# Moving six weight blocks into spare on-chip rooms, and gathering the first experts from partial top-k results

## The chip, the cores and the metric

The kernel runs on the 8 cores of one Trainium2 chip. Each core computes 64 of the 512 tokens by itself; nothing is exchanged between cores. The metric is device time in microseconds (us) of the slowest core. Each core has TensorE (PE, matrix products), VectorE (DVE), ScalarE (ACT), GpSimd (POOL), SyncE (SP, which here only issues transfers), and 16 DMA engines that bring data from HBM into the on-chip memory.

## The reference

One transformer block in float32 on 512 tokens of width 1024. Cut to what matters here:

```python
ya = diff_attention(qa, ka, va, rel_bias, lam)          # 4 heads, two maps each
yb = causal_attention(qb, kb, vb)                       # 8 latent heads: 128 "nope" + 64 "rope" columns
merged = g[:, :, 0] * (ya @ da_proj) + g[:, :, 1] * (yb @ mla_proj)
x = x + merged @ w_out
h2 = rms_norm(x, ffn_norm)
# peer: 8 heads, two halves of 128 keys each
q = (h2 @ w_query).reshape(b, s, 8, 2, 128)
scores = einsum('bshcp,hcnp->bshcn', q, sub_keys)
s1, i1 = top_k(scores[..., 0, :], 16); s2, i2 = top_k(scores[..., 1, :], 16)
cand = s1[..., :, None] + s2[..., None, :]              # 256 sums
top, pos = top_k(cand, 16); eidx = i1 * 128 + i2 at pos
gate = softmax(top)
x = x + sum over heads and 16 picks of gate * gelu(h2 . u_table[eidx]) * v_table[eidx]
```

Each token needs 8 x 16 = 128 rows of two tables of 16384 rows; a row of both tables together is 8 KB.

## The kernel before

A core keeps its 64 tokens twice on the 128 partitions (token, and half of the heads or columns), so many products are pairs of 64-column matmuls: group g = 0 writes partitions 0 to 63 of a bank of PE's accumulator memory, g = 1 partitions 64 to 127. `halves` is the helper for products with weights (L399 in before), always in the order g = 0, g = 1.

**Weights.** SP issues all weight transfers from one program, in the order of the list `STREAM`. Most are blocks of 2 MB that go round a ring of four rooms (`ring`, `RING = 4`); a block's transfer waits until the block four places ahead of it has been used (`used`). The last eight are `da0, da1, out0, out1, query0 .. query3`. Three things lie aside of the ring: `uv`, the keys and `mla0`.

**Attention.** After the key projections come the scores: tiles 0 to 3 are the differential heads (L461, a pair of matmuls each), tiles 4 to 7 the latent heads, for which `scores` adds a nope product (L466) and a rope product (L467) for each g. DVE scales each tile and takes its maximum (`logits_of`, L1064 to L1068), ACT takes exponentials, PE turns them (L481, L482) and multiplies (L620 and after). Then follow, on PE in one fixed order, the value products, `mla0`, `mla1`, `da0`, `da1`, `out0`, `out1`, and `query0` to `query3` (all L399), each query followed by `key_scores` (L721, L734).

**Routing.** There are four rounds; a round serves two heads (one on either half of the partitions) and yields 16 *units*. A unit is one pick for all 128 rows: `route(k)` on DVE takes the top 16 of both halves (L1268 to L1276), the top 16 of the 256 sums (`cand_row`), and turns places into expert numbers `chosen` (L1298 to L1308), then waits for ACT's exponential and makes the gates (L1312 to L1316).

**Units.** POOL gathers each unit (128 rows of 8 KB, 1 MB) with an indirect transfer (L385). `DEEP = 8` units are in flight, in the ring's four rooms; unit i waits until unit i - 8 has been summed. DVE multiplies a unit's first half with h2 (L1328), ACT takes gelu and scales a diagonal (L1013, L781), PE adds the second half (L771). In before, DVE does `route(0)`, then at unit 0 `route(1)`, at unit 8 `route(2)`, at unit 22 `route(3)`.

## Time and profile before

| what | value |
|---|---|
| median of 3 runs | 456.48 us (454.45 to 456.53) |
| profiled execution, its own time | 455.7 us |
| span of the slowest core (core 3) in it | 453.8 us |
| span of the fastest core (core 6) in it | 444.2 us |
| busy share: PE, DVE, ACT, POOL | 75%, 47%, 32%, 19% |
| moved by DMA | 125.06 MB, mean 276 GB/s |
| chain that ended last | PE 40%, DMA 38%, DVE 9%, POOL 7% |

The profile is one execution on the slowest core. The span runs from a core's first to its last instruction; the run's own time has 1.9 us around it. A row of the chain names what released each step, followed back from the end. Times in rows are us from the start of the core's span, durations marked mean are ns.

### The profile page before, as it was taken

How to read it: one execution, taken by the hardware profiler on the slowest of the kernel's cores; microseconds unless marked ns; L12 is line 12 of the kernel's file. 1: busy time of each engine (PE TensorE's matmuls, PEld its weight loads, DVE VectorE, ACT ScalarE, POOL GpSimd, SP SyncE). 2: the span in 40 equal slices, each digit the busy share in tenths (PEclk: the TensorE clock that was granted, in tenths of full speed). 3: DMA queues.
4: the chain of work that ended last, by engine and by line, in shares of the span. 5: the costliest groups of instructions: out<-in, count | busy, mean ns of one | idle time of the engine just before them, and what ended most of it. 6: DMA issues, size and time to landing. Idle time of an engine off the chain costs nothing.

```text
span 453.8 us, 4355 instructions; the slowest of 8 cores (444.2 to 453.8 us)
## 1 busy us (share of the span) xinstructions
PE 340.1 (75%) x1550; PEld 161.4 (36%) x1550; DVE 211.5 (47%) x439; ACT 145.7 (32%) x330; POOL 84.2 (19%) x89
## 2 busy tenths in 40 slices
PE   0699899999999999999788462756176666565664
PEld 0366676777455358565445110100010101001010
DVE  1943433331868650022159739733974343343343
ACT  2541552443559333150121423321332212122121
POOL 1991000000000000000005241332133322332200
PEclk9999999999999999999899565565565555565556
DMA  7999976746691922499995999999999999999992
GB/s 169 267 340 326 288 278 148 282 127 256 186 336 56 337 105 91 186 302 300 315 355 170 297 326 341 333 343 316 349 332 341 332 334 335 342 335 330 336 368 111
DMA packets 15384, 125.06 MB, mean 276 GB/s; under 512 B 1759, under 2 KB 1887, under 8 KB 3716
## 3 DMA queue, kind: packets, MB, share of 16 engines
q0 software_dynamic: 9504, 68.16, 44.6%
q1 hardware_dynamic: 5420, 55.39, 37.1%
q10 hardware_dynamic: 440, 1.24, 1.0%
q8 instruction: 12, 0.20, 0.2%
q14 instruction: 8, 0.07, 0.1%
HBM read 124.52 MB, written 0.27 MB: 275 GB/s over the span
## 4 chain that ended last, share of the span: by engine, by line
PE 40%; DMA 38%; DVE 9%; POOL 7%; issue 3%; ACT 2%; another core or an unknown queue 0%; SPq 0%; POOLq 0%; ACTq 0%
DMA ring<-in_experts,chosen 30%; PE wide_bank L399 10%; PE wide_bank L421 9%; DMA ring<-in_w 7%; PE wide_bank L771 4%; PE wide_bank L620 3%; PE wide_bank L428 3%; DVE region_c L1328 2%; POOL ring L385 2%; POOL x_sum L368 2%; POOL x_sq L366 2%; DMA ring<-in_xT 2%; PE wide_bank L467 2%; PE wide_bank L466 2%; PE wide_bank L445 2%
## 5 line engine op out<-in xcount | busy, mean ns | idle before, releaser
L771 PE MATMUL wide_bank<-ring,region_c 128*64 128x512 f32 x256 | 113.5, 1003 | 83.5 <-ACT region_c L781 83.5
L385 POOL DMA_INDIRECT ring<-in_experts,chosen x64 | 60.2, 941 | 332.0 <-DVE chosen L1308 205.1
L1328 DVE CUSTOM_DVE_ANT_0 region_c<-ring,wide_bank 128x1024 f32<-128x1024 f32 x64 | 78.1, 1221 | 92.0 <-DMA ring<-in_experts,chosen 90.2
L771 PEld LDWEIGHTS wide_bank<-ring,region_c 128*64 128x64 f32 x256 | 19.5, 195 | 176.2 <-ACT region_c L781 171.4
L421 PE MATMUL wide_bank<-x_part,w_part 128*128 128x512 f32 x264 | 66.5, 404 | 17.4 <-DVE x_part L1103 15.4
L1013 ACT ACTIVATE region_b<-region_b,small 128x1 f32<-128x1 f32 x64 | 18.8, 294 | 136.0 <-DVE region_b L1328 136.0
L421 PEld LDWEIGHTS wide_bank<-x_part,w_part 128*128 128x128 f32 x264 | 49.0, 191 | 33.1 <-issue 15.3
L1029 DVE TENSOR_TENSOR w_part<-ring,w_part 128x1024 fp32r<-128x1024 f32 x11 | 15.6, 1421 | 45.2 <-ACT w_part L781 45.0
L399 PE MATMUL wide_bank<-ring,region_b 128*64 128x256 f32 x256 | 32.0, 404 | 3.6 <-DMA ring<-in_w 3.5
L399 PEld LDWEIGHTS wide_bank<-ring,region_b 128*64 128x64 f32 x256 | 18.7, 145 | 14.9 <-DMA ring<-in_w 3.9
L399 PE MATMUL wide_bank<-ring,hoT 128*64 128x256 f32 x192 | 21.9, 381 | 0.0
L809 ACT ACTIVATE squares<-wide_bank 128x512 f32<-128x512 f32 x18 | 10.7, 592 | 28.5 <-PE wide_bank L421 23.2
L781 ACT ACTIVATE w_part<-ring 128x1024 fp32r<-128x1024 f32 x11 | 11.6, 1058 | 20.1 <-DMA ring<-in_w 20.1
L399 PEld LDWEIGHTS wide_bank<-ring,hoT 128*64 128x64 f32 x192 | 13.5, 137 | 8.7 <-issue 2.6
L620 PE MATMUL wide_bank<-weightT,ring 128*128 128x256 f32 x64 | 14.5, 379 | 0.0
L428 PE MATMUL wide_bank<-ckv_part,uk_part 128*128 128x512 f32 x48 | 12.7, 407 | 0.0
L1103 DVE SCALAR_TENSOR_TENSOR x_part<-ring,consts,x_part 128x512 fp32r<-128x512 f32 x8 | 11.7, 1536 | 1.7 <-ACT x_part L781 1.7
L620 PEld LDWEIGHTS wide_bank<-weightT,ring 128*128 128x128 f32 x64 | 11.9, 190 | 1.4
L1232 DVE TENSOR_TENSOR logits<-wide_bank,rtotal 128x512 f32<-128x512 f32 x1 | 0.7, 692 | 24.8 <-PE wide_bank L645 24.8
L781 ACT ACTIVATE region_c<-squares,region_b 128x64 f32<-128x64 f32 x32 | 11.1, 348 | 1.0
L781 ACT ACTIVATE region_c<-late_eyes,region_b 128x64 f32<-128x64 f32 x32 | 11.1, 348 | 1.0
L399 PE MATMUL wide_bank<-ring,logits 128*64 128x256 f32 x96 | 10.8, 381 | 0.0
(234 smaller groups left out, 362.6 us busy)
## 6 DMA issues: line engine op xcount, KB each, us to landing
ring<-in_w SPq DMA_DIRECT2D x18, 2048.0 KB, 15.2
ring<-in_w SPq DMA_DIRECT2D x2, 1536.0 KB, 8.2
ring<-in_w SPq DMA_DIRECT2D x2, 1152.0 KB, 6.8
ring<-in_w SPq DMA_DIRECT2D x4, 512.0 KB, 13.2
ring<-in_xT SPq DMA_DIRECT2D x4, 512.0 KB, 11.1
ring<-in_xtok SPq DMA_DIRECT2D x1, 2048.0 KB, 10.9
region_a<-in_w SPq DMA_DIRECT2D x1, 2048.0 KB, 8.3
bias<-by_distance POOLq DMA_DIRECT2D x2, 512.0 KB, 19.3
```

What stands on the lines that cost most here:

```text
L385: nc.gpsimd.indirect_dma_start(pair_rows(i % DEEP), None, dram["experts"][:, :], bass.IndirectOffsetOnAxis(ap=chosen[:, i:i + 1], axis=0)) ...
L399: ins = mm(dest[g * OWN:(g + 1) * OWN, col:col + width], left(c, g), right[:, c, g * width:(g + 1) * width], start=(first and c == order[0 ...
L421: last = mm(dest, w_part[k % 2][a][:, c * P:(c + 1) * P], x_part[b][:, c, :], start=(c == 0 and n == 0), stop=(c == DC - 1 and n == 2))
L428: last = mm(dest, uk_part[a][:, c, col:col + P], ckv_part[b][c], start=(c == 0 and n == 0), stop=(c == RC - 1 and n == 2))
L620: last = mm(dest[:, k * 256:(k + 1) * 256], x_tok[:, b, c * P:(c + 1) * P], weightT[:, b, :], start=(b == 0), stop=(b == TB - 1))
L771: last = mm(bank[7][g * OWN:(g + 1) * OWN, :], weighted_eye[:, i % DIAGS, :], expert_rows(1, i % DEEP)[:, g * HALF:(g + 1) * HALF], start= ...
L781: return nc.scalar.activation(dest, source, ACT.Copy, scale=scale)
L809: nc.scalar.activation(squares[:, n % 4, :], source, ACT.Square).then_inc(k_sq, 1)
L1013: nc.scalar.activation(gelu[:, i:i + 1], dots[:, i:i + 1], ACT.Gelu, scale=small[:, 6:7]).then_inc(gelued, 1)
L1029: v.tensor_tensor(w_part[k % 2][1][:], key_weights(k), w_part[k % 2][0][:].bitcast(F32), ALU.subtract).then_inc(w_lo, 1)
L1103: v.scalar_tensor_tensor(x_part[1][:, c, :], ring[0][:, c * T:(c + 1) * T], gain(G_ATTN + c), x_part[0][:, c, :].bitcast(F32), ALU.mult, A ...
L1328: v.tensor_tensor_reduce(product, expert_rows(0, i % DEEP), h2_rows, 1.0, 0.0, ALU.mult, ALU.add, dots[:, i:i + 1]).then_inc(dotted, 1)
```

## The change

Six blocks get another room or another moment, three groups of waits change with that, and the routing of round 0 is cut in pieces.

1. `out1`, `query1`, `query2` and `query3` leave the ring for rooms made of tiles that are dead by then (`room_a` .. `room_e`, `region_c`). `STREAM` now ends in `da0, da1, out0, query0`. SP issues `out1` after `mla0` once all scores have their maxima, `query2` right behind `da0`, and `query1` and `query3` right behind `query0`.
2. Gathers go to the rooms of `da0`, `da1`, `out0`, `query0`; the first eight no longer wait for the query products.
3. Unit 0 is gathered as soon as the best of either half is known (its sum is the best of all 256), units 1 to 7 when the first eight places are, 8 to 15 with the rest.
4. `route(1)` is done before unit 0's product; the gates leave `route` and are made after the products of units 0, 3, 11 and 25.
5. In `scores`, both nope products are issued, then both rope products.

```diff
-ROUTED_AT = {0: 1, 8: 2, 22: 3}
+ROUTED_AT = {8: 2, 22: 3}
+GATED_AT = {0: 0, 3: 1, 11: 2, 25: 3}
...
-          + [(f"{n}{s}", DC * T) for n in ("da", "out") for s in range(2)]
-          + [(f"query{s}", DC * T) for s in range(4)])
-ASIDE = [("uv", RC * D), ("mla0", DC * T)]
+          + [(name, DC * T) for name in ("da0", "da1", "out0", "query0")])
+ASIDE = [("uv", RC * D), ("mla0", DC * T), ("out1", DC * T)] + [(f"query{s}", DC * T) for s in range(1, 4)]
...
+    out1 = chunks_of(region_c[:, 4 * T:9 * T], 5) + chunks_of(room_d[:, 0:3 * T], 3)
+    query_late = [chunks_of(room_a[:], 6) + chunks_of(room_c[:], 2), chunks_of(room_e[:]), chunks_of(room_b[:])]
...
+                    sp.wait_ge(maxed, TILES)
+                    out1_dram = dram["w"][len(STREAM) + 2]
+                    sp.dma_start(region_c[:, 4 * T:9 * T], out1_dram[:, 0:5 * T]).then_inc(out1_in, 16)
+                    sp.dma_start(room_d[:, 0:3 * T], out1_dram[:, 5 * T:]).then_inc(out1_in, 16)
+                elif name == "da0":
+                    sp.dma_start(room_e[:], dram["w"][len(STREAM) + 4][:, :]).then_inc(query_in[1], 16)
+            sp.wait_ge(yb_mm, 1)
+            query1_dram = dram["w"][len(STREAM) + 3]
+            sp.dma_start(room_a[:], query1_dram[:, 0:6 * T]).then_inc(query_in[0], 16)
+            sp.dma_start(room_c[:], query1_dram[:, 6 * T:]).then_inc(query_in[0], 16)
+            sp.dma_start(room_b[:], dram["w"][len(STREAM) + 5][:, :]).then_inc(query_in[2], 16)
...
-                if i % TOPK == 0:
-                    pool.wait_ge(numbered, i // TOPK + 1)
-                if i < DEEP:
-                    pool.wait_ge(pq_mm, i // 2 + 1)
-                else:
+                if i == 0:
+                    pool.wait_ge(best_numbered, 1)
+                elif i == 1 or i == TOPK // 2 or (i % TOPK == 0 and i):
+                    pool.wait_ge(numbered, 1 if i == 1 else i // TOPK + 2)
+                if i >= DEEP:
                     pool.wait_ge(summed, i - DEEP + 1)
...
-                for g in range(2):
-                    part = dest[g * OWN:(g + 1) * OWN, :]
-                    own = slice(g * OWN, (g + 1) * OWN)
-                    if a < DA_TILES:
+                parts = [(dest[g * OWN:(g + 1) * OWN, :], slice(g * OWN, (g + 1) * OWN)) for g in range(2)]
...
+                    for g, (part, own) in enumerate(parts):
                         mm(part, qnT[:, j, own], kn[:, 2 * j + g, :], start=True, stop=False)
-                        last = mm(part, qrT[:, j, own], kr_gained[:], start=False, stop=True)
+                    for part, own in parts:
+                        last = mm(part, qrT[:, j, own], kr_gained, start=False, stop=True)
...
-                if k == 1:
-                    pick_exps(0)
+            pick_exps(0)
+            pick_exps(1)
...
+                    top16(*found, range(2))
+                    chain(v.tensor_copy(top_f[:, 0:2, 0:1], top_i[:, 0:2, 0:1]))
+                    v.scalar_tensor_tensor(chosen[:, 0:1], top_f[:, 0, 0:1], float(KEYS), top_f[:, 1, 0:1], ALU.mult,
+                                           ALU.add).then_inc(best_numbered, 1)
+                    top16(*found, range(2, 5))
...
+                    top16(*found, range(2))
+                    numbers_of(k, 0, TOPK // 2)
+                    top16(*found, range(2, 5))
...
             route(0)
+            route(1)
             dve.wait_ge(h2_spread, 1)
...
+                if i in GATED_AT:
+                    gates_of(GATED_AT[i])
```

The new `numbers_of(k, a, b)` holds the seven instructions that turned all 16 places into numbers, on places a to b only; `gates_of(k)` holds the gate instructions that stood at the end of `route`.

On PE, the place of two latent score tiles (4 and 5), behind the last `key_sums`. `region_a` holds the nope keys, `kr_gained` (in the changed kernel a part of `room_d`) the rope keys. Before:

```order
L466 MATMUL wide_bank<-region_a,qnT 64x512
L467 MATMUL wide_bank<-kr_gained,qrT 64x512
L466 MATMUL wide_bank<-region_a,qnT 64x512
L467 MATMUL wide_bank<-kr_gained,qrT 64x512
L466 MATMUL wide_bank<-region_a,qnT 64x512
```

and of the change:

```order
69 L494 MATMUL wide_bank<-region_a,qnT 64x512 x2
70 L496 MATMUL wide_bank<-room_d,room_e 64x512 x2
71 L494 MATMUL wide_bank<-region_a,qnT 64x512 x2
72 L496 MATMUL wide_bank<-room_d,room_e 64x512 x2
73 L510 MATMUL wide_bank<-diag,logits 128x128 x8
```

The same eight matmuls now stand as neighbours that write different halves of the partitions.

On SP, the last transfers and what each waits for. Before:

```order
24 L348 DMA region_a<-in_w 128x4096 [waits scored]
25 L338 DMA ring<-in_w 128x4096 [waits g_mm]
26 L338 DMA ring<-in_w 128x4096 [waits va_mm] x2
27 L338 DMA ring<-in_w 128x4096 [waits mla_mm]
28 L338 DMA ring<-in_w 128x4096 [waits da_mm] x2
29 L338 DMA ring<-in_w 128x4096 [waits out_mm] x2
```

and of the change:

```order
24 L363 DMA region_a<-in_w 128x4096 [waits scored]
25 L367 DMA region_c<-in_w 128x2560 [waits maxed]
26 L368 DMA room_d<-in_w 128x1536
27 L353 DMA ring<-in_w 128x4096 [waits g_mm]
28 L371 DMA room_e<-in_w 128x4096
29 L353 DMA ring<-in_w 128x4096 [waits va_mm] x2
30 L353 DMA ring<-in_w 128x4096 [waits mla_mm]
31 L375 DMA room_a<-in_w 128x3072 [waits yb_mm]
32 L376 DMA room_c<-in_w 128x1024
33 L377 DMA room_b<-in_w 128x4096
```

Rows 25 and 26 are `out1`, 28 is `query2`, 29 is `da1` and `out0`, 30 is `query0`, 31 and 32 are `query1`, 33 is `query3`: no transfer waits for `da_mm` or `out_mm` any more.

On DVE, the start of `route(0)` in the change (in before all of the top 16 of both, with the numbers behind):

```order
141 L1299 MAX_INDEX top_i<-top,wide_bank 128x8
142 L1340 CAST top_f<-top_i 128x2 [waits dve_inner]
143 L1341 SCALAR_TENSOR_TENSOR chosen<-top_f 128x1 [waits dve_inner]
144 L1301 MATCH_REPLACE region_a<-top,wide_bank 128x128 x2
```

and further on

```order
152 L1299 MAX_INDEX pos<-best,region_a 128x8 [waits dve_inner]
153 L1313 TENSOR_SCALAR half_i<-pos 128x8 [waits dve_inner]
154 L1314 TENSOR_SCALAR half_i<-pos 128x8
155 L1315 CAST half_f<-half_i 128x2x8 [waits dve_inner]
156 L1316 TENSOR_TENSOR region_c<-half_f,consts 128x2x128 [waits dve_inner]
157 L1318 TENSOR_TENSOR region_c<-region_c,top_f 128x2x128 [waits dve_inner]
158 L1320 TENSOR_REDUCE region_b<-region_c 128x2x8 [waits dve_inner]
159 L1323 SCALAR_TENSOR_TENSOR chosen<-region_b 128x7 [waits dve_inner]
160 L1301 MATCH_REPLACE region_a<-best,region_a 128x256
```

The number of unit 0 and those of units 1 to 7 are each written ahead of the rest of the search.

## Rows read from the trace of the kernel before

**Rows 1.** Spans and granted clock of cores 3 and 6

```profile
core 3: 453.8 us, clock 0.791
...
core 6: 444.2 us, clock 0.801
```

**Rows 2.** Core 3 by stretch: busy us (instructions) per engine, PE clock, DMA share, GB/s

```profile
205.00:240.00 35.00, 29.16 (x240) 17.29 (x237) 11.61 (x44) 5.25 (x17) 0.00 (x0) 0.95 0.95 313
224.00:228.00 4.00, 4.00 (x22) 2.18 (x20) 0.00 (x0) 0.24 (x1) 0.00 (x0) 0.61 1.01 328
240.00:244.00 4.00, 3.11 (x28) 1.69 (x24) 3.79 (x11) 0.75 (x2) 1.96 (x2) 0.99 0.01 4
260.00:320.00 60.00, 33.57 (x84) 6.34 (x82) 34.96 (x88) 16.53 (x44) 19.66 (x21) 0.57 0.99 332
```

**Rows 3.** Timeline of PE, core 3, around the score tiles: start, duration

```profile
137.48 1.08 PE L461 MATMUL wide_bank<-region_b,qaT 128*64 128x512 f32 x4
...
146.22 1.02 PE L466 MATMUL wide_bank<-region_a,qnT 128*64 128x512 f32 x2
147.17 1.07 PE L467 MATMUL wide_bank<-kr_gained,qrT 64*64 64x512 f32 x2
...
149.17 1.07 PE L467 MATMUL wide_bank<-kr_gained,qrT 64*64 64x512 f32 x2
...
165.18 0.66 PE L482 MATMUL wide_bank<-consts,logits 128*128 128x128 f32 x4
```

**Rows 4.** Who waited for whom: total us, times, longest

```profile
DVE logits L1064 <- PE wide_bank L467: 5.5, 3, 3.1
```

**Rows 5.** Timeline of DVE, core 3: the scaling of score tile 4

```profile
151.19 0.75 DVE L1064 SCALAR_TENSOR_TENSOR logits<-wide_bank,factor,region_c 128x512 f32<-128x512 f32 x1
```

**Rows 6.** DMA issues from 207 to 210 us (query0): KB, us to landing

```profile
ring<-in_w SPq DMA_DIRECT2D x1, 2048.0 KB, 15.2
```

**Rows 7.** Timeline of PE, core 3, out and query products

```profile
214.11 0.44 PE L671 MATMUL wide_bank<-consts,region_b 128*128 128x128 f32 x2
215.33 5.40 PE L399 MATMUL wide_bank<-ring,region_b 128*64 128x256 f32 x48 [0.78 <-DMA ring<-in_w]
...
223.78 3.58 PE L399 MATMUL wide_bank<-ring,region_b 128*64 128x256 f32 x16 [2.68 <-DMA ring<-in_w]
...
231.76 0.66 PE L734 MATMUL wide_bank<-region_c,region_a 128*64 128x128 f32 x8 [0.47 <-ACT region_a L781]
```

**Rows 8.** Timeline of PE, core 6, the same products

```profile
211.28 0.44 PE L671 MATMUL wide_bank<-consts,region_b 128*128 128x128 f32 x2
...
224.33 0.66 PE L734 MATMUL wide_bank<-region_c,region_a 128*64 128x128 f32 x8 [0.47 <-ACT region_a L781]
```

**Rows 9.** Timeline of DVE, core 3, route(0)

```profile
232.46 0.50 DVE L1268 MAX8 top<-wide_bank 128x8 f32<-128x128 f32 x2 [3.11 <-PE wide_bank L734]
...
233.34 0.29 DVE L1270 FIND_INDEX8 top_i<-top,wide_bank 128x8 uint32<-128x128 f32 x1
...
236.59 0.42 DVE L1270 FIND_INDEX8 pos<-best,region_a 128x8 uint32<-128x256 f32 x1
...
238.65 0.17 DVE L1298 TENSOR_SCALAR half_i<-pos 128x16 uint32<-128x16 uint32 x1
...
241.32 0.17 DVE L1308 SCALAR_TENSOR_TENSOR chosen<-region_b 128x16 uint32<-128x16 f32 x1
```

**Rows 10.** Timeline of POOL: gathers of units 0, 7 and 8

```profile
241.77 1.03 POOL L385 DMA_INDIRECT ring<-in_experts,chosen  x1 [205.10 <-DVE chosen L1308]
...
252.37 0.93 POOL L385 DMA_INDIRECT ring<-in_experts,chosen  x1 [0.27 <-issue]
260.30 0.94 POOL L385 DMA_INDIRECT ring<-in_experts,chosen  x1 [7.00 <-PE wide_bank L771]
```

**Rows 11.** Chain that ended last, core 3: start, us, what (its last transfer)

```profile
427.98 18.80 DMA ring<-in_experts,chosen
```

**Rows 12.** Timeline of DVE, core 3: first gate instruction of route(1)

```profile
254.24 0.17 DVE L1312 TENSOR_REDUCE gate_sum<-region_b 128x1 f32<-128x16 f32 x1 [2.02 <-ACT region_b L999]
```

More of the change, by code:

```diff
@@ L304, in nth @@
         return NORMS.index(norm) + 1
[L308 removed]
+    small_guess = {"own": [inv_k[:, 5, k * OWN:(k + 1) * OWN] for k in range(2)], "all": [rinv, inv_k[:, 6, :]]}
     at = 0
@@ L399, in halves @@
                         ins = mm(dest[g * OWN:(g + 1) * OWN, col:col + width], left(c, g),
-                                 right[:, c, g * width:(g + 1) * width], start=(first and c == order[0]),
+                                 right[c][:, g * width:(g + 1) * width], start=(first and c == order[0]),
                                  stop=(last and c == order[-1]))
@@ L696, in out_project @@
             def out_project(s, order, **ends):
-                return halves(bank[2 + s], turned_own(mergedT), slot(f"out{s}", DC), order, **ends)
+                return halves(bank[2 + s], turned_own(mergedT), out1 if s else slot("out0", DC), order, **ends)
             pe.wait_ge(mT_out, 1)
```

163 lines of the change are left out of this document (93 added, 70 removed).

## The prediction, on record before the changed kernel ran

> **What bounds the kernel now.** I read the spans of the cores first, then the stretches, then the chain back from the end.
>
> The chain ends in DMA: the last link of any size is a gather that lands at 427.98 + 18.80 = 446.8 us [rows 11]. The stretches say why: from 260 us on, DMA is at a share of 0.99 and 332 GB/s while no compute engine is near full [rows 2]. A unit is 128 rows of 8 KB, 1.049 MB, so it costs 1.049 / 332 = 3.16 us, and 64 of them 202.2 us. Counted back from 446.8, the flow of data starts at 244.6, which is 2.8 us behind the first gather issued at 241.77 [rows 10]. So the second half of the kernel is one long transfer with a fixed length, and its start is set by the number of the first expert. Ahead of it, DMA is idle: 0.01 and 4 GB/s from 240 to 244 [rows 2]. Nothing is in the way but the chain that makes the number: PE through attention, out and query products, then route(0) on DVE, 9.3 us from its first MAX at 232.46 to the gather [rows 9, 10].
>
> The reader should also see that PE waits for weights in that chain: 0.78 us for out1 and 2.68 us for query0 [rows 7], which landed 15.2 us after its issue [rows 6]. Core 6, which ends 9.6 us earlier [rows 1], runs the same products without either wait [rows 8].
>
> **Part 1: the order in `scores`.** This is the least visible part of the diff. In before, a tile of the latent heads is four matmuls (two records each) which follow each other at 1.0 us: nope at 146.22, rope at 147.17, and the second rope at 149.17, 4.0 us a tile [rows 3]. A tile of the other heads is a pair g = 0, g = 1, four records, in 1.0 us [rows 3]: neighbours that write different halves run side by side. In before no two neighbours of a latent tile do that usefully, since each waits in line with the one of its own half. In the change both nope products are neighbours and so are both rope products, so a tile should take 2.0 us. No row shows a rope pair (64 rows of PE instead of 128) side by side. Bounds: if only the nope pair gains, a tile takes 3.0 us and four tiles give 4.0; if both gain, 8.0. If none, 0, for which nothing in the rows speaks. The nearest row is the pair of the other heads, so I take 8.0.
>
> The Trainium skill, page "TensorEngine Tiling (Array Packing)", section Key Properties, says that different tiles of the array can load and multiply in parallel, and that a change of tiling mode drains the engine. By it the rope pair, which is a mode of its own, would run in parallel too, and two drains a tile would go as well; that is the 8.0. No row shows the 64-row pair.
>
> Is the 8.0 on the path? DVE stood waiting for the rope product three times, 5.5 us in all [rows 4], so PE leads. Tile 6 needs tile 4's scaling, done at 151.19 + 0.75 = 151.94 [rows 5]; in the change PE would come to it after two tiles and 2 us of turning, at 146.2 + 6.0 = 152.2, so it just fits. From there PE's fixed order runs on from 165.18 [rows 3] without a long wait, all of it 8.0 earlier.
>
> **Part 2: the rooms.** out1 leaves before da0, in the quiet time of DMA. From da0 on, the queue holds da0, query2, da1, out0, query0, query1, query3: 14.7 MB. At the 313 GB/s of the stretch 205 to 240 [rows 2], one block takes 6.7 us. With part 1, da0 starts at about 175; query0 is fifth and would be through at 208.5, or about 4 later if the blocks behind it share with it, as query0's own 15.2 us now suggest. PE is free for it at 223.78 - 2.68 = 221.1 now [rows 7], so at 212.3 once the 8.0 and out1's 0.78 are gone; 208.5 fits, and 4 later just fits. So query0 should be there, and out1 surely. What that gives is read off core 6: from the turn at 211.28 to the key scores at 224.33 is 13.05 us there, and 214.11 to 231.76 = 17.65 us on core 3 [rows 7, 8]. The difference of 4.6 is the two waits and a slow query0 product: 3.58 us, at a clock of 0.61 in 224 to 228 [rows 2, 7], right behind the wait. I take the 4.6 whole; bounds 0 (query0 late again) to 4.6. The queue's last block is through at 175 + 7 x 6.7 = 222, ahead of the gathers.
>
> **Part 3: numbers earlier.** Key scores come at 231.76 - 12.6 = 219.2, the first MAX at 219.9. Unit 0 needs only the two MAX and two FIND (to 233.63, 1.2 us) and two small instructions of 0.2: it leaves at about 221.9. Units 1 to 7 need: to the end of the FIND at 237.01 (4.55 us after the MAX), plus 0.4 for the two new instructions, plus `numbers_of` on eight places. On 16 it takes 238.65 to 241.49 = 2.84 us [rows 9]; three of its instructions halve in width, I take 1.9 (bounds 1.4 and 2.84), and 0.3 to POOL. Sum 7.15 against 9.3 now: 2.15 earlier. Besides, unit 0's 3.16 us of data then already moved, in idle time.
>
> **Part 4: what is added.** Splitting adds some 1.6 us to route(0), DVE work hidden as long as eight units are in flight. The wait to look at is unit 8's, for unit 0's sum. Now it is issued 260.30 - 232.46 = 27.8 us after the first MAX [rows 9, 10]. The change adds 1.6 and removes the 2.02 us wait for the exponential [rows 12] and one set of gates: at most 27.4 behind 219.9, so 247.3. The data of units 1 to 7 flow from about 229.9 for 22.1 us, to 252.0, and a gather must be issued 2.8 us ahead: 249.2. About 2 us of slack; POOL itself issues eight gathers in 10.6 us [rows 10], faster than they land. Gates after units 3, 11 and 25, and the other rooms, cost DVE and PE the same instructions as before, under cover of DMA.
>
> **Sum.** 8.0 + 4.6 + 2.15 + 3.16 = 17.9 us. Check by the flow: units 1 to 63 leave at 219.9 + 7.15 = 227.1, flow from 229.9 for 63 x 3.16 = 199.1, to 429.0, against 446.8. The profiled execution took 455.7 us, so 437.8; the median of the runs is 456.48, 0.8 above it, so **438.6 us**.
>
> **Rivals.**
> - *Half a pair.* The rope pair stays serial: 4.0 us less gain, 442.6. For it: no row of such a pair; against: its records look like the nope ones. 0.11.
> - *query0 late.* query1 and query3 are issued with it and share its transfer, and the wait and the low clock stay: 438.6 + 4.6 = 443.2. For it: the 15.2 us of now, with one or two behind it [rows 6]; against: the 4 us of room. 0.12. The Trainium skill, page "DMA: Bandwidth & Descriptors", section "Queues, rings and completion order", says that each engine consumes a queue's descriptors in ring order, by which the later blocks would hardly delay it; the 15.2 us are more than such an order gives.
> - *The eight run dry.* Unit 8 comes later than 249.2; each us late is a us at the end. If DVE's and ACT's steps miss by 5, 442. For it: only 2 us of slack; against: the estimate took every step at its present length. 0.08.
> - *Slower.* query3 is now the very last block, and ACT takes the exponentials of round 0 only behind round 3's scores; without them no gate, no sum of unit 0, no unit 8. From the landing of query3 to unit 8 there are some 14 us, so it costs nothing until 235 and a us for each us after; it makes the kernel slower than before only beyond 253, 31 us behind its due time of 222. 0.03.
> - *No change.* Each gain is eaten by another wait ahead of route(0), for instance tile 6 on DVE together with query0: 454 to 458. 0.03.
>
> The forecast (434 to 441.5) gets 0.63. The range of 8 in 10 takes in the half pair and the late query0, alone but not together (447): 434 to 446. A measurement of this kernel can tell 0.5%, 2.3 us, from no change. Faster by more: 0.63 + 0.11 + 0.12 + 0.08 = 0.94; within: 0.03; slower: 0.03.
>
> **What would show it.** Latent tiles at 2.0 us of PE each, and the first L649 product (L620 before) near 158; no wait of PE for `ring` or the rooms between 200 and 215, clock 1.0 there; first gather near 222, the second near 227; POOL's unit 8 before 249; DMA at 0.99 from 231 to the end, last landing near 429. It would be wrong if the gathers flowed slower than 332 GB/s, or if the cores that are ahead now gained and the slowest did not.

## The result: 443.0 us against 456.5

| | before | after |
|---|---|---|
| median of 4 runs each | 456.5 us (454.45 to 457.26) | 443.0 us (442.15 to 443.58) |
| profiled execution | 455.7 us | 442.15 us |
| slowest core in it | 3, span 453.8 us | 7, span 440.3 us |

The ratio is 0.971, with a 95% interval of 0.9674 to 0.9745: 13.5 us faster. Forecast were 438.6 us, that is 17.9 us faster, and a range of 434 to 446.

The spans and granted clocks of the cores come first, because the slowest core is another one now:

```profile
core 2: 432.4 us, clock 0.804
core 3: 435.9 us, clock 0.798
core 4: 440.2 us, clock 0.791
...
core 7: 440.3 us, clock 0.790
```

Core 3, from which the forecast was worked out, went from 453.8 [rows 1] to 435.9 us, which is the 17.9 us of the forecast, but by luck: 1.8 us of it is that its first latent tile came at 144.46 instead of 146.22, ahead of anything that the change touches, and its way from there missed the forecast by as much. The time of a kernel is that of its slowest core, though, and cores 4 and 7 gained less. So the profile after has to be read on core 7, against the rows of core 3 before. First the latent score tiles, in the timeline of PE:

```profile
149.02 1.03 PE L494 MATMUL wide_bank<-region_a,qnT 128*64 128x512 f32 x4
149.97 1.08 PE L496 MATMUL wide_bank<-room_d,room_e 64*64 64x512 f32 x4
150.98 1.08 PE L494 MATMUL wide_bank<-region_a,qnT 128*64 128x512 f32 x4
151.99 1.08 PE L496 MATMUL wide_bank<-room_d,room_e 64*64 64x512 f32 x4
...
160.52 1.25 PE L649 MATMUL wide_bank<-room_e,ring 128*128 128x256 f32 x5
```

Both pairs now stand as one line of four records and 1.0 us each, the rope pair (64 rows of PE) just as the nope pair; in [rows 3] each line held two records. From the first latent tile to the first L649 product it is 11.5 us, on each of the eight cores; before it was 19.46 us (146.22 to 165.68 on core 3). That is 7.96 us, against 8.0 forecast. But the first latent tile is at 149.02 here, and was at 146.22 on core 3 before: 2.8 us are lost ahead of anything that the change touches. The first row of this table by stretch shows by what; its columns are those of [rows 2] (busy time and instructions of each engine, PE's granted clock, DMA share, GB/s):

```profile
20.00:145.00 125.00, 123.60 (x623) 81.19 (x624) 56.78 (x93) 57.86 (x110) 14.31 (x11) 0.95 0.73 242
...
190.00:210.00 20.00, 20.00 (x164) 12.35 (x162) 3.69 (x9) 6.40 (x14) 0.00 (x0) 0.90 0.96 332
...
224.00:228.00 4.00, 3.61 (x30) 2.06 (x32) 2.73 (x16) 0.34 (x1) 1.03 (x1) 1.00 0.00 0
...
260.00:320.00 60.00, 27.72 (x68) 5.22 (x70) 42.62 (x114) 17.21 (x44) 15.91 (x17) 0.58 0.99 341
```

The granted clock was 0.95 from 20 to 145 us on core 7. DMA has nothing to do from 224 to 228 us, so the weights are all there before the first gather. The same stretch of core 3 of this execution, and of core 3 before:

```profile
20.00:145.00 125.00, 123.39 (x651) 81.60 (x651) 60.91 (x103) 62.44 (x118) 14.52 (x11) 1.00 0.73 242
```

```profile
20.00:145.00 125.00, 121.76 (x642) 81.04 (x643) 59.53 (x98) 60.47 (x115) 14.45 (x11) 1.00 0.73 243
190.00:210.00 20.00, 20.00 (x198) 13.60 (x196) 4.10 (x9) 6.00 (x13) 0.00 (x0) 1.00 0.80 262
```

The second row of either table is the surprise. From 190 to 210 us PE was granted 0.90 on core 7 now, with DMA at a share of 0.96, where it was granted 1.00 with DMA at 0.80 before. All eight cores have 0.87 to 0.90 there. Shorter stretches show that this is no level but a mean. Core 7, then core 3:

```profile
55.00:60.00 5.00, 5.00 (x34) 2.60 (x34) 2.52 (x4) 2.89 (x5) 0.00 (x0) 0.81 0.94 333
190.00:192.00 2.00, 2.00 (x16) 1.18 (x14) 0.69 (x1) 0.00 (x0) 0.00 (x0) 0.81 0.96 320
194.00:198.00 4.00, 4.00 (x38) 2.50 (x36) 1.18 (x4) 3.65 (x9) 0.00 (x0) 1.00 1.01 315
...
204.00:206.00 2.00, 2.00 (x18) 1.28 (x16) 0.85 (x2) 0.00 (x0) 0.00 (x0) 0.81 1.05 393
```

```profile
55.00:60.00 5.00, 5.00 (x42) 3.17 (x39) 3.11 (x5) 2.58 (x5) 0.00 (x0) 1.00 0.97 350
190.00:196.00 6.00, 6.00 (x56) 3.81 (x54) 1.16 (x2) 4.05 (x6) 0.00 (x0) 1.00 0.97 328
198.00:208.00 10.00, 10.00 (x74) 5.74 (x72) 1.69 (x4) 0.77 (x2) 0.00 (x0) 0.81 1.00 351
```

The clock goes down to 0.81 and back to 1.00 while PE is busy all the time, once for 10 us or more, once for a few. On core 7 it does so at 55 us too, long before anything that the change touches, and cores 4 to 7 do it together, core 6 at a DMA share of 0.66:

```profile
55.00:60.00 5.00, 5.00 (x37) 3.27 (x34) 3.72 (x5) 1.76 (x4) 0.00 (x0) 0.81 0.66 238
```

What it costs is seen in PE's timeline on the products of `da`, `out` and the queries:

```profile
197.40 10.74 PE L428 MATMUL wide_bank<-ring,logits 128*64 128x256 f32 x88
...
218.04 1.95 PE L428 MATMUL wide_bank<-ring,region_b 128*64 128x256 f32 x16 [0.56 <-ACT region_b L810]
...
224.39 0.66 PE L763 MATMUL wide_bank<-region_c,region_a 128*64 128x128 f32 x8 [0.47 <-ACT region_a L810]
```

The query0 product at 218.04 waits 0.56 us for ACT and for no transfer, and nor does any product of out1: the two waits of [rows 7] are gone. Yet from the first L649 product to the first MAX it is 64.6 us, where it was 66.8 on core 3 and 62.2 on core 6 before. In the mean of the eight cores it did not move: 64.7 before, 64.6 now. The 88 records of 197.40 take 10.74 us here and 9.72 on core 7 of the rerun `e6_after_again` below. Then the gathers. DVE has its first MAX at 225.09:

```profile
225.09 0.50 DVE L1297 MAX8 top<-wide_bank 128x8 f32<-128x128 f32 x2 [3.11 <-PE wide_bank L763]
```

```profile
226.93 1.03 POOL L414 DMA_INDIRECT ring<-in_experts,chosen  x1 [188.23 <-DVE chosen L1341]
232.25 0.98 POOL L414 DMA_INDIRECT ring<-in_experts,chosen  x1 [4.28 <-DVE chosen L1323]
...
239.60 0.93 POOL L414 DMA_INDIRECT ring<-in_experts,chosen  x1 [0.27 <-issue]
250.71 0.94 POOL L414 DMA_INDIRECT ring<-in_experts,chosen  x1 [10.17 <-PE wide_bank L800]
```

Unit 0 leaves 1.84 us behind the MAX (forecast 2.0), units 1 to 7 at 7.15 us (forecast 7.15), unit 8 at 25.6 (forecast at most 27.4). The chain from the end shows the last transfer:

```profile
413.11 20.18 DMA ring<-in_experts,chosen
...
437.12 0.69 DVE region_b L1385
```

It lands at 433.29, against 446.78 [rows 11]: 13.5 us earlier, as the whole kernel.

With four marks (the first latent tile, the first L649 product, the first MAX, DVE's last instruction) the whole difference is told in four terms:

| term | before, core 3 | after, core 7 | moved | forecast |
|---|---|---|---|---|
| start to first latent tile | 146.22 | 149.02 | +2.8 | 0 |
| to first L649 product | 19.46 | 11.50 | -8.0 | -8.0 |
| to first MAX | 66.8 | 64.6 | -2.2 | -4.6 |
| to the end | 218.2 | 212.0 | -6.2 | -5.3 |
| sum | 450.7 | 437.1 | -13.5 | -17.9 |

The mean of the last term over the eight cores went from 216.8 to 211.4, by 5.4. Below, "the way to the MAX" is the third term and "the way to the end" the fourth.

### The profile page after: what moved, and what is told of

Read it like the earlier page. It is cut to its first block, busy times and chain, and to the rows that moved or that the text cites. A ratio compares the mean times of both kernels' runs of the same rounds, so it can differ in the third digit from the quotient of the medians.

```text
span 440.3 us, 4366 instructions; the slowest of 8 cores (432.4 to 440.3 us)
## 1 busy us (share of the span) xinstructions
PE 335.2 (76%) x1550; PEld 162.6 (37%) x1550; DVE 212.4 (48%) x448; ACT 145.3 (33%) x330; POOL 84.1 (19%) x89
## 4 chain that ended last, share of the span: by engine, by line
PE 48%; DMA 33%; DVE 11%; ACT 2%; issue 2%; POOL 2%; SPq 0%; POOLq 0%; ACTq 0%
DMA ring<-in_experts,chosen 31%; PE wide_bank L428 14%; PE wide_bank L450 13%; PE wide_bank L800 4%; PE wide_bank L649 3%; PE wide_bank L457 3%; DVE x_part L1132 3%; DVE region_c L1380 2%; POOL ring L414 2%; DMA ring<-in_xT 2%; PE wide_bank L474 2%; PE wide_bank L657 2%; PE wide_bank L496 1%; PE wide_bank L510 1%; PE wide_bank L494 1%
## 5 line engine op out<-in xcount | busy, mean ns | idle before, releaser
L450 PE MATMUL wide_bank<-x_part,w_part 128*128 128x512 f32 x264 | 69.2, 417 | 15.0 <-DVE x_part L1132 14.8
L450 PEld LDWEIGHTS wide_bank<-x_part,w_part 128*128 128x128 f32 x264 | 51.1, 199 | 31.5 <-issue 15.5
L428 PE MATMUL wide_bank<-ring,hoT 128*64 128x256 f32 x192 | 23.4, 400 | 0.0
L838 ACT ACTIVATE room_a<-wide_bank 128x512 f32<-128x512 f32 x18 | 10.7, 593 | 31.4 <-PE wide_bank L450 25.4
L428 PE MATMUL wide_bank<-ring,region_b 128*64 128x256 f32 x128 | 16.0, 396 | 0.7 <-ACT region_b L810 0.6
L649 PE MATMUL wide_bank<-room_e,ring 128*128 128x256 f32 x64 | 14.5, 379 | 0.0
L649 PEld LDWEIGHTS wide_bank<-room_e,ring 128*128 128x128 f32 x64 | 11.8, 190 | 1.4
L810 ACT ACTIVATE region_c<-room_a,region_b 128x64 f32<-128x64 f32 x32 | 11.1, 348 | 2.6 <-DVE room_a L1367 1.6
L428 PEld LDWEIGHTS wide_bank<-ring,region_b 128*64 128x64 f32 x128 | 9.3, 141 | 6.0 <-issue 1.7
L810 ACT ACTIVATE region_c<-room_e,region_b 128x64 f32<-128x64 f32 x32 | 11.1, 348 | 1.1
## 6 DMA issues: line engine op xcount, KB each, us to landing
ring<-in_w SPq DMA_DIRECT2D x4, 512.0 KB, 13.5
```

The lines of the kernel that those rows point to most:

```text
L428: ins = mm(dest[g * OWN:(g + 1) * OWN, col:col + width], left(c, g), right[c][:, g * width:(g + 1) * width], start=(first and c == order[0 ...
L450: last = mm(dest, w_part[k % 2][a][:, c * P:(c + 1) * P], x_part[b][:, c, :], start=(c == 0 and n == 0), stop=(c == DC - 1 and n == 2))
L649: last = mm(dest[:, k * 256:(k + 1) * 256], x_tok[b][:, c * P:(c + 1) * P], weightT[:, b, :], start=(b == 0), stop=(b == TB - 1))
L810: return nc.scalar.activation(dest, source, ACT.Copy, scale=scale)
L838: nc.scalar.activation(squares[:, n % 4, :], source, ACT.Square).then_inc(k_sq, 1)
```

## The experiments

The kernels ran in three groups of four, each group on one chip and beside the kernel before on that chip (451.43, 454.37 and 451.85 us). Differences in us are taken within a group. The changed kernel itself was not in the first group, so there it can be compared only by its ratio to the kernel before (0.967 to 0.971 in its three measurements).

**First group: which part brings what, and does the full queue lower the clock?** `e1_old_scores` is the changed kernel with the old order of score matmuls:

```diff
                     for g, (part, own) in enumerate(parts):
                         mm(part, qnT[:, j, own], kn[:, 2 * j + g, :], start=True, stop=False)
-                    for part, own in parts:
                         last = mm(part, qrT[:, j, own], kr_gained, start=False, stop=True)
```

> The changed kernel with the old order in the latent score tiles (nope, rope, nope, rope). Theory: the order alone is worth 8.0 us, all of it on the path (four tiles at 4.0 instead of 2.0 us of PE); the time is 443.0 + 8.0 = 451.0, and from the first latent score to the first product with weightT a core takes 19.5 us instead of 11.5. Rival: the products after the tiles are held by DVE or by weights anyway, so that the time stays within 2 us of 443.

Measured: 449.96 us, ratio 0.9939 (0.9903 to 0.9976), so only 1.5 us faster than the kernel before. The first latent tile to the first L649 product is 19.46 us again on every core, so the 8.0 are the order's. More was lost to the clock: on cores 0 and 1, and only there, the way to the MAX is 68.6 and 68.2 us, and 62.2 on the other six. Core 0 by stretch:

```profile
190.00:210.00 20.00, 20.00 (x170) 12.83 (x168) 3.26 (x7) 6.01 (x13) 0.00 (x0) 0.83 0.94 319
210.00:225.00 15.00, 14.44 (x106) 8.28 (x104) 3.38 (x8) 2.00 (x7) 0.00 (x0) 0.81 0.99 335
```

Two executions in which the clock of cores 0 and 1 was not low took 445.3 and 445.5 us.

`e2_scores_only` is the kernel before with the new order alone (the reverse edit):

> The kernel before with nothing but the new order in the latent score tiles. Theory: every wait of SP for a room of the ring comes 8.0 us earlier too, so the whole 8.0 arrive at the end: 456.5 - 8.0 = 448.5. DMA in 190 to 210 stays at a share of about 0.8 to 0.9, and if DMA load is what lowered PE's clock there in the changed kernel (0.88 to 0.90), the clock stays near 1.00 here. Rival: PE now catches up with the ring's weights, more waits appear at out1 and query0, and the gain is under 5 us: 451.5 or more.

Measured: 443.29 us, ratio 0.9821 (0.9795 to 0.9848): 8.1 us faster. So the least visible part of the diff, alone, gives more than half of the whole gain, and PE leads there. The way to the MAX is 62.2 to 63.8 us on all cores, without a single room.

`e3_whole_route` is the changed kernel with `route(0)` in one piece, so all 16 numbers come together:

```diff
-                if i == 0:
-                    pool.wait_ge(best_numbered, 1)
-                elif i == 1 or i == TOPK // 2 or (i % TOPK == 0 and i):
-                    pool.wait_ge(numbered, 1 if i == 1 else i // TOPK + 2)
+                if i % TOPK == 0:
+                    pool.wait_ge(numbered, i // TOPK + 1)
...
-                    numbers_of(k, 0, TOPK // 2)
-                    top16(*found, range(2, 5))
+                top16(*found)
```

> The changed kernel with route(0) in one piece: units 0 to 7 wait for all 16 numbers, as before the change; rooms, order of scores, route(1) and gates stay as changed. Theory: the first gather of the flow leaves 2.2 us later and unit 0's 3.2 us of data fall into the flow again: 443.0 + 5.3 = 448.3. Rival: unit 0 alone brings nothing because unit 8 is what is late (it left 25.6 to 30.1 us behind the first MAX), and then only about 1 to 2 us are lost: 444.5; DVE is even 1.6 us quicker to unit 0's product here.

Measured: 447.62 us, ratio 0.9867 (0.9826 to 0.9907). Cores 0 and 1 again have the low clock (68.6 and 68.2 us to the MAX, 62.2 elsewhere); two executions without it took 444.2 and 444.3, no less than `e2_scores_only`. The way to the end is 216.7 us in the mean of the cores, against 215.9 in `e2_scores_only` and 211.3 in `e1_old_scores`, which has the rooms and the early numbers. So with the rooms in place the early numbers are worth 5.4 us, the rooms without them bring nothing, and the stretches of its core 3 show where their gain stays: the transfers are done early and DMA then waits for the numbers, at a share of 0.33.

```profile
190.00:210.00 20.00, 19.56 (x172) 12.26 (x170) 3.96 (x9) 4.76 (x11) 0.00 (x0) 1.00 1.00 332
210.00:225.00 15.00, 12.49 (x106) 7.70 (x108) 7.93 (x36) 3.47 (x11) 0.00 (x0) 1.00 0.33 116
```

`e4_small_queries` is the changed kernel that loads only the first eighth of query1, query2 and query3 and uses it for all eighths, so that the queue of transfers is not full; it leaves out 5.5 MB of transfers and computes other scores in rounds 1 to 3:

```diff
-                    sp.dma_start(room_e[:], dram["w"][len(STREAM) + 4][:, :]).then_inc(query_in[1], 16)
+                    sp.dma_start(room_e[:, 0:T], dram["w"][len(STREAM) + 4][:, 0:T]).then_inc(query_in[1], 16)
...
```

> The changed kernel, but of query1, query2 and query3 only the first eighth is loaded, and each of their products uses that eighth eight times (left out: seven eighths of these weights, so the routing of rounds 1 to 3 is another one). PE, DVE and ACT do the same instructions; DMA has 5.5 MB less to move between 176 and 222 us. Theory: PE's granted clock of 0.88 to 0.90 in 190 to 210, on all cores of the changed kernel and on none of the kernel before, comes with DMA at full share beside a full PE; here it is back near 1.00, the first MAX comes about 2.4 us sooner after the first weightT product (62.2 us instead of 64.6), and the time is about 440.6. Rival: the clock is the same 0.88 to 0.90 without these transfers, and the time is 443.

Measured: 435.72 us, ratio 0.9659 (0.9639 to 0.9679), 15.7 us faster than before. DMA is at 0.59 to 0.76 from 190 to 210 us, the clock at 1.00, and the way to the MAX is 62.2 us on all eight cores, as forecast. This looked like the answer: a full queue lowers the clock. But `e3_whole_route` already speaks against it: on its core 0 the clock stays at 0.81 when no transfer is left and PE is busy:

```profile
226.00:228.00 2.00, 2.00 (x18) 1.27 (x18) 1.86 (x12) 0.00 (x0) 0.00 (x0) 0.81 0.00 0
```

The next group tests it further.

**Second group: the changed kernel again, and the queue spread.** `e6_after_again` is the changed kernel, unchanged:

> The changed kernel itself once more, beside the three that follow. Wanted is how often PE's granted clock falls in 190 to 210 us: in its first profile it was 0.87 to 0.90 on all 8 cores, with the rooms alone (route in one piece) 0.81 on cores 0 and 1 and 1.00 on the others. Theory (DMA at full share beside a full PE lowers the clock of some cores in some executions): single times spread over 3 us or more, the highest about 4 us above the lowest. Rival (the low clock belonged to one chip): all cores at 1.00 there and times within 1.5 us. The ratio to the kernel before should again be near 0.971, 13 us.

Measured: 439.9 us, ratio 0.9673 (0.9632 to 0.9714). Core 3 by stretch:

```profile
50.00:80.00 30.00, 29.86 (x166) 21.34 (x168) 11.58 (x16) 13.70 (x25) 0.00 (x0) 0.94 0.74 199
190.00:210.00 20.00, 20.00 (x179) 12.64 (x178) 4.25 (x10) 6.77 (x15) 0.00 (x0) 1.00 1.00 334
210.00:225.00 15.00, 13.10 (x112) 7.95 (x110) 4.45 (x21) 3.14 (x11) 0.57 (x1) 1.00 0.82 279
```

DMA is at 1.00 and the clock is at 1.00 too, on all cores, and the way to the MAX is 62.2 us on all eight. A full queue is not enough to lower the clock: the theory falls in that form. Core 5 meets the forecast's marks nearly to the tenth: MAX at 219.94 (219.9), unit 0 at 221.78 (221.9), unit 1 at 227.09 (227.1). Its end does not: its way to the end is 214.4 us, where 212.9 had been worked out. The slowest is core 3, whose first latent tile came at 148.89 after a stretch at a clock of 0.94 and two gaps of PE (2.17 us at 50 and 1.64 at 125). Its terms against core 3 before are +2.7, -8.0, -4.6 and -4.9.

`e5_spread` asks for query1 to query3 later, each behind other work:

```diff
-                elif name == "da0":
-                    sp.dma_start(room_e[:], dram["w"][len(STREAM) + 4][:, :]).then_inc(query_in[1], 16)
-            sp.wait_ge(yb_mm, 1)
+            sp.wait_ge(da_mm, 2)
...
+            sp.wait_ge(out_mm, 1)
+            sp.dma_start(room_e[:], dram["w"][len(STREAM) + 4][:, :]).then_inc(query_in[1], 16)
+            sp.wait_ge(out_mm, 2)
```

> The changed kernel with query1, query2 and query3 in their new rooms but issued as late as before the change (behind da1's product, out0's, out1's), so that DMA has 2 to 4 MB less to do in 176 to 210 us and the weights end at about 226 instead of 222. Theory: DMA's share in 190 to 210 falls to about 0.9, the clock stays at 1.00 on all cores, the first product with weightT to the first MAX takes 62.2 us, as with the small queries; nothing is later, since each query lands ahead of its product; 2 to 4 us faster than the changed kernel, and less spread. Rival: the clock does not depend on when these blocks are moved, and the time is that of the changed kernel, or query3 lands in the way of unit 0 and it is 1 to 2 us slower.

`e8_spread_exps` is that, with ACT taking the exponentials of round 0 behind round 2's scores rather than round 3's:

```diff
-            pick_exps(0)
+                if k == 2:
+                    pick_exps(0)
```

> As the one before, and ACT takes the exponentials of round 0 after round 2's scores instead of after round 3's, so that the gates of round 0 and the sum of unit 0 do not wait for query3. Theory: unit 8 left in time on most cores (25.6 to 30.1 us behind the first MAX, against 29.3 needed), so that it changes the time by less than 1 us. Rival: the eight units in flight run dry where PE's clock is low in round 3, and an earlier unit 8 brings 1 to 2 us.

Measured: 441.09 us, ratio 0.9697 (0.9659 to 0.9736), and 440.04, ratio 0.9682 (0.9631 to 0.9733). Neither differs from `e6_after_again`. In `e5_spread` the share in 190 to 210 us is 0.84 to 0.88 and the clock 1.00, as its theory had it, but nothing is gained, as its rival had it: where the clock isn't low anyway, a thinner queue is worth nothing. In `e8_spread_exps` the 1.05 us between the two lie within the intervals, so its theory (under 1 us) and its rival (1 to 2) are not told apart. Unit 8 still leaves up to 28.5 us behind the MAX on cores 0 to 3, so the exponentials are not what makes it late there.

`e7_split_only` is the kernel before with the new order and the new routing but no rooms:

> The kernel before with the new order of scores and the new routing (route(0) in pieces, route(1) ahead of unit 0, gates after units) but with all eight blocks in the ring as before, so gathers of units 2 to 7 wait for the query products two by two. Theory: with the new order DMA is at a share of 0.93 to 1.00 from 190 us on in any case, so an earlier number finds the queue still full of weights; it brings 1 to 3 us over the order alone (443.3 on the chip where the kernel before takes 451.4, a ratio of 0.982): ratio 0.976 to 0.980. Rooms alone brought little over the order too. Rival: the earlier numbers bring their 5.3 us by themselves, ratio 0.970, as much as the whole change.

Measured: 444.3 us, ratio 0.9777 (0.9719 to 0.9836), 4.4 us slower than the changed kernel beside it. PE, POOL and the stretches of its core 3:

```profile
209.64 5.40 PE L403 MATMUL wide_bank<-ring,region_b 128*64 128x256 f32 x48 [1.56 <-DMA ring<-in_w]
...
216.67 1.95 PE L403 MATMUL wide_bank<-ring,region_b 128*64 128x256 f32 x16 [1.26 <-DMA ring<-in_w]
```

```profile
225.56 1.03 POOL L389 DMA_INDIRECT ring<-in_experts,chosen  x1 [188.21 <-DVE chosen L1316]
230.88 0.98 POOL L389 DMA_INDIRECT ring<-in_experts,chosen  x1 [4.28 <-DVE chosen L1298]
...
242.55 0.94 POOL L389 DMA_INDIRECT ring<-in_experts,chosen  x1 [4.82 <-PE wide_bank L403]
```

```profile
210.00:225.00 15.00, 12.41 (x106) 7.28 (x104) 3.38 (x14) 3.14 (x11) 0.00 (x0) 1.00 1.00 323
225.00:245.00 20.00, 14.89 (x126) 9.08 (x122) 18.06 (x74) 3.89 (x11) 7.70 (x8) 0.91 0.99 337
```

The number of unit 0 comes as early as in the changed kernel, 1.84 us behind the MAX. But DMA is at 1.00 with weights when it comes, and later gathers wait for query products to give back their rooms (4.82 us). The early number finds nothing idle. Its way to the end is 215.9 us in the mean of the cores, against 213.0 in `e6_after_again`. And PE waits for out1 and query0 again: the way to the MAX is 64.5 us on core 3, and 62.2 to 64.2 on the others, where it is 62.2 on all cores with the rooms. So the rooms bring up to 2.3 us ahead of the MAX and 2.8 behind it.

**Third group: the clock once more, the term of unit 0, and a version meant to beat both.** `e9_after_third` is the changed kernel and `e10_spread_again` is `e5_spread`, both unchanged.

> The changed kernel once more, beside the next three, to see whether the lower granted clock in 190 to 210 us comes back, and as their base. From the two measurements so far (0.971 and 0.9673 of the kernel before): 0.965 to 0.974. If TensorE is granted 0.9 there on any core, that core's way from the first weight product to the first MAX is 64 us or more; otherwise it is 62.2.

> The changed kernel with query1 to query3 asked for later, each behind a different piece of work, so that the transfers between 190 and 210 us have a share of about 0.86 instead of 1.0. If the full share is what lowers the clock, this kernel shows 62.2 us on every core on a chip where the changed kernel shows 64 or more, and is about 2 us faster there; on a chip where the changed kernel shows 62.2 too, it is 0 to 2 us slower, as it was. Theory of chance (the clock falls by the execution and the chip, whatever the transfers do): both kernels show low clocks alike, or neither does.

Measured: 437.27 us, ratio 0.9684 (0.966 to 0.9707), and 437.6, ratio 0.9689 (0.9666 to 0.9712). Both have a clock of 1.00 from 190 to 210 us and 62.2 us to the MAX on all cores, with DMA at 0.98 to 1.00 and at 0.81 to 0.87. The low clock did not come back, so this pair does not tell the two theories on it apart. Cores whose first latent tile is late are there again (core 5 at 147.16 in the one, core 7 at 149.61 in the other), with a clock of 0.95 and 0.90 from 110 to 145 us. They also have a gap of PE. Core 5, `e9_after_third`:

```profile
121.92 2.66 PE L457 MATMUL wide_bank<-ckv_part,uk_part 128*128 128x512 f32 x6 [1.94 <-issue]
```

Core 6 of `e10_spread_again` stands 2.94 us at the same product, keeps a clock of 1.00, and has its first latent tile at 146.98. What PE waits for there the profile does not show.

`e11_unit0_late` is the changed kernel with unit 0 gathered together with units 1 to 7:

```diff
                 if i == 0:
                     pool.wait_ge(best_numbered, 1)
-                elif i == 1 or i == TOPK // 2 or (i % TOPK == 0 and i):
-                    pool.wait_ge(numbered, 1 if i == 1 else i // TOPK + 2)
+                if i in (0, TOPK // 2) or (i % TOPK == 0 and i):
+                    pool.wait_ge(numbered, 1 if i == 0 else i // TOPK + 2)
```

> The changed kernel with unit 0 gathered together with units 1 to 7 rather than ahead of them. The forecast's term: unit 0's data (3.16 us of every gather's time) then come behind the wait, so the end is 3.0 to 3.3 us later, about 443 where the changed kernel has 440. Rival: unit 8 and the later numbers bind anyway, and the end moves by under 1 us.

Measured: 440.69 us, ratio 0.9771 (0.9747 to 0.9795), so 3.4 us slower than `e9_after_third` beside it; 3.0 to 3.3 were expected. In the mean of the cores of the two profiles the way to the end is 215.2 and 210.8 us. Unit 0's data (3.16 us) do move in idle time in the changed kernel, and the term stands. It is not measured quite alone: the first of the eight gathers leaves 7.73 us behind the MAX here, where unit 1 left at 7.15, so some 0.6 us of the loss is a later start.

`e12_eight_by_eight` finds the first eight numbers from 8 x 8 sums. It also takes the exponentials of round 0 behind round 2's scores, as `e8_spread_exps` does:

```diff
+                    chain(v.tensor_tensor(cand8, top[:, 0, 0:8].unsqueeze(2).to_broadcast([P, 8, 8]),
+                                          top[:, 1, 0:8].unsqueeze(1).to_broadcast([P, 8, 8]), ALU.add))
+                    top16([cand_row[:, 0:64]], [cand_row[:, 0:64]], [best[:, 0, :]], [pos[:, 0, :]], range(2))
+                    numbers_of(0, 0, 8, 3)
                     top16(*found, range(2, 5))
...
-                if k:
-                    top16(*found)
-                else:
-                    top16(*found, range(2))
-                    numbers_of(k, 0, TOPK // 2)
-                    top16(*found, range(2, 5))
+                top16(*found, range(5) if k else range(2, 5))
```

> A version that may beat both: the eight best sums can only come from the eight best of either half, so the first eight numbers are taken from 8 x 8 sums ahead of the search for the halves' places 9 to 16; the second query's key scores on TensorE wait for the whole of the first route instead. The numbers of units 1 to 7 then come about 2.6 us earlier (three searches over 256 scores and one sum over 256 less ahead of them, one sum over 64 and two searches over 64 in their place). If units 1 to 7 still set the pace, the end is 2.0 to 2.6 us earlier than the changed kernel's. Rival: the queue of gathers now runs without a gap behind unit 0, and unit 8 (its number, and the buffer that unit 0 leaves) becomes what is late: then 0 to 1 us.

Measured: 436.91 us, ratio 0.9687 (0.9665 to 0.9708), the same as `e9_after_third` (437.27). The numbers do come earlier: unit 1 leaves 4.3 us behind the MAX on every core, not 7.15. On cores 4 to 7 the way to the end shortens from 210.7 to 209.2 us in the mean; on cores 0 to 3 it grows from 210.8 to 211.5. Core 1 shows why. POOL, then the stretches:

```profile
222.43 0.98 POOL L415 DMA_INDIRECT ring<-in_experts,chosen  x1 [1.45 <-DVE chosen L1326]
...
247.65 0.94 POOL L415 DMA_INDIRECT ring<-in_experts,chosen  x1 [16.99 <-PE wide_bank L801]
```

```profile
244.00:248.00 4.00, 3.11 (x8) 1.00 (x10) 3.75 (x9) 2.99 (x11) 0.35 (x1) 0.57 0.94 363
248.00:252.00 4.00, 4.00 (x22) 1.26 (x18) 3.68 (x10) 1.81 (x7) 3.19 (x4) 1.00 0.41 133
```

Unit 8 leaves 29.5 us behind the MAX there, and DMA runs dry (0.41 in 248 to 252). On core 5 unit 8 leaves at 25.1, and the same stretch has a share of 1.01. So the rival held. Where unit 8 is in time, 1.5 of the 2.8 us reach the end, less than the 2.0 to 2.6 expected; where it is late, none do, and the slowest core (core 2) is one of these. The next wait was unit 8's.

## Why the forecast held, and where 4.4 us of it went

**What bounds the kernel: held.** From 260 us DMA is at 0.99 and 341 GB/s, and the last transfer moved by as much as the kernel.

**Part 1, 8.0 us: held.** It is 7.96 us on every core, and `e2_scores_only` gives 8.1 us alone; the half pair did not occur. The rows after show the rope pair, which no row of before did, in 1.0 us. The Trainium skill, page "TensorEngine Tiling (Array Packing)", section Key Properties, says that different tiles of the array can run in parallel; the trace agrees for the pairs of the new order. The rows before show that it takes more than different halves. Nope 0 and nope 1 did not overlap with rope 0 between them. And rope 0 (half 0, 64 rows) and nope 1 (half 1, 128 rows) were neighbours that write different halves, and still followed each other at 1.0 us. The prediction passed over that pair. All pairs that ran side by side were neighbours with the same number of rows; whether the number of rows is what matters was not tried.

**Part 2, 4.6 us for the rooms: this is the step that failed.** Its mechanism held: no product of out1 or query0 waits for a transfer, and in the eight cores of both reruns the way to the MAX is the 62.2 us of core 6. In the first measurement it was 64.6, so the term was 2.2 against core 3, and 0.1 in the mean of the cores. The step assumed "slow query0 product" would go and all else would stay, "clock 1.0 there"; instead PE was granted 0.87 to 0.90 from 190 to 210 us on all cores. The size was too large besides. It was read off two cores of the kernel with the old order of scores; with the new order and no rooms the way is 63.8 us at most in `e2_scores_only` and 64.5 in `e7_split_only`, so there at most 1.6 and 2.3 us were left for the rooms to take, even at a clock of 1.00. How much the kernel before waited on those chips isn't seen. What else the rooms are worth is that DMA is empty when the numbers come. Both together show in the 4.4 us between `e7_split_only` and `e6_after_again`, and without the early numbers they are nothing (`e3_whole_route`). Parts 2 and 3 were added as if each stood alone.

**The early stretch, 0 us: missed.** The forecast took the slowest core's start as given. The first latent tile of the slowest core is at 149.02, 148.89 and 147.16 in the three profiles of the changed kernel, against 146.22 before, each behind a stretch of 30 us or more with a granted clock of 0.94 to 0.96. In the first these are falls to 0.81 on cores 4 to 7; cores 2 and 3 of that execution had 1.00 and were there at 142.65 and 144.46. In the other two PE also stood still (2.17 and 1.64 us, and 1.94 us), and the clock was low only right behind a gap. The forecast had put this term at nothing without a reason. With the clock of 190 to 210 us this makes 2.8 + 2.4 = 5.2 us, and 0.9 more than forecast came back on the way to the end: 4.3, the 4.4 but for rounding.

**Part 3, 5.3 us: held.** 1.84 and 7.15 us behind the MAX; 5.4 us in the mean of the cores, and 5.4 between `e3_whole_route` and `e1_old_scores` on one chip. Unit 0 is most of it (3.4 us in `e11_unit0_late`, some 0.6 of it a later start).

**Part 4, 2 us of slack for unit 8: held for cores 4 to 7** (25.6 us behind the MAX), and too large for cores 1 to 3: 29.1 to 30.1 us there, where at most 27.4 had been worked out. The gather of unit 8 was needed by 29.3 us behind the MAX, so only core 3 was clearly behind that. These were not the slowest cores, so nothing of it shows in the time.

**The rivals.** query0 late came out near the measured time (443.2) and by the wrong mechanism: query0 was not late. The Trainium skill, page "DMA: Bandwidth & Descriptors", section "Queues, rings and completion order", says that a queue's descriptors are consumed in ring order, by which query1 and query3 would not hold query0 up. The trace agrees: on core 7 query0 landed 10.2 us after its issue (15.2 before), the two parts of query1, asked for behind it, 14.5 and 15.0 us after theirs, and query3 20.1. query3 last did not happen either: query3's product started at 237.29 on core 7, in its turn. That the eight run dry was seen on core 1 of `e12_eight_by_eight`, where unit 8 left at 29.5 us; core 7 of the first measurement, with 25.6, was not in danger of it.

## What to carry to other kernels

In these kernels two matmuls that write different halves ran side by side only as neighbours in program order with the same number of rows, so look at the timeline for pairs that stand apart: here a new order gave 8 us. A resource that is the end's bound gains from an early start only if it is also idle at that time, so cost "earlier" and "emptier" together and not as two terms. And work a forecast out for the core that will be slowest, not for the one that is slowest now: a fix that takes a wait from the late core leaves the next one in front, with its own small losses.

## What the runs showed of the hardware

**A low granted clock while PE is busy, in some executions.** In the first measurement all eight cores had 0.87 to 0.90 from 190 to 210 us; `e1_old_scores` and `e3_whole_route` had 0.81 to 0.84 on cores 0 and 1, worth 6.4 us of the way to the MAX. PE was busy throughout from 190 to 210 us, and DMA at 0.92 to 1.00. Read in stretches of 2 us, the granted clock has one value while it is low, 0.81, on every core and in all three kernels: cores 4 to 7 together, cores 0 and 1 together, cores 2 and 3 together some 8 us later. The Trainium skill, page "TensorE: Matmul & The Clock Gate", section "Seeing it yourself", tells of a peak-current limit that takes a whole die to 13/16 of its clock (1.95 GHz) while dense matmuls run on it. 13/16 is 0.8125, and the trace agrees with the level. It differs in the extent: in `e1_old_scores` cores 0 and 1 had 0.81 from 194 us on and core 2, on the same die, 1.00. A full share of DMA is neither enough nor needed. `e6_after_again`, `e9_after_third`, `e11_unit0_late` and `e12_eight_by_eight` had the same shares and a clock of 1.00. In the other direction, core 6 had 0.81 from 55 to 60 us at a share of 0.66, and core 0 of `e3_whole_route` kept 0.81 from 226 to 228 us with no transfer at all. Whether full transfers make a fall likelier (`e4_small_queries` and `e2_scores_only` had none on the chip of `e1_old_scores`), or the chip and the execution alone decide, stays open: only the first measurement and the first group had it, and the two later groups, on other chips, did not.

**The other low clock.** A low clock can also follow a gap of PE. In `e6_after_again` the 24 products of one key tile on core 3, and on core 7 the same:

```profile
50.13 7.33 PE L450 MATMUL wide_bank<-x_part,w_part 128*128 128x512 f32 x24 [2.17 <-DVE w_part L1058]
```

```profile
50.30 5.73 PE L450 MATMUL wide_bank<-x_part,w_part 128*128 128x512 f32 x24 [1.44 <-DVE w_part L1058]
```

Core 3 stood 2.17 us and then ran at a mean clock of 0.66 from 50 to 55 us, partly at the lower level of 1.2 GHz; it took 1.6 us more for the same work. With a second gap of 1.64 us at 125 us it became the core that set the time.

**A stall of ACT on one half of the cores.** In the first measurement and in `e12_eight_by_eight`, most of cores 0 to 3 have a gap in ACT while gathers run, and no core of 4 to 7 has one. On the chip of the first group it is the other half: in `e4_small_queries` cores 4 to 7 have the gap and cores 0 to 3 none, and in `e1_old_scores` unit 8 leaves up to 29.3 us behind the MAX on cores 5 to 7. In `e12_eight_by_eight`, core 1, and core 5 at the same place in the program:

```profile
233.00 0.47 ACT L811 ACTIVATE region_a<-wide_bank,small 128x256 f32<-128x256 f32 x1 [7.71 <-remote]
```

```profile
226.92 0.48 ACT L811 ACTIVATE region_a<-wide_bank,small 128x256 f32<-128x256 f32 x1 [3.07 <-PE wide_bank L429]
```

The query2 product ahead of it was through at 228.3 on core 1 and 226.9 on core 5, so ACT was about 4.7 us late on core 1. Unit 8 is about as much later there (29.5 against 25.1 us). Both cores have one transfer of the instruction queue (0.02 MB) in that stretch; whether ACT waited for it was not tried.

**The flow of gathers differs from chip to chip.** The changed kernel's way to the end was 211.4, 213.0 and 210.8 us in the mean of the cores in its three profiles. That is as much as some of the terms above, so only kernels of one group were compared.
